# First FFN: the halo's group of columns takes 16 columns of each half too

## What was changed

In the first FFN the halo's group is 64 columns wide (HW = HN + 2 * HE): the 32 of the halo, then the first 16 of A, then the first 16 of B. The groups of A and B are columns 16 to 511 of each half, 496 wide. Every matmul of gate, up and down, silu, product and add of the first FFN has the new widths; the number of matmuls is the same. The narrow ones are 2112 (22 pairs x 4 x 16, and 44 blocks x 16), the wide ones 4224.

What goes with it:
- edge copies the 16 columns of a half out of xn into xnh, once for A (behind the halo's normalisation) and once for B (behind the last five of B's normalised blocks). The first H unit waits for both.
- the H unit of a down pair is followed by three adds instead of one: into h of A, into h of B, into hh.
- the squares of h on ScalarE, and the writing of h to memory on SyncE's queue, wait for the halo's adds of their blocks as well.
- the order of the first three pairs of the first slice: three units of A, and then B and H in turn for each pair.
- the scratch of the halo's silu has two buffers instead of four; the halo's product buffer grows within G, and the tails kept for the convolution's second half (ztail) now lie in G.

The second FFN, the mixer and everything after it are as before; the mixer's halo matmuls read the first 32 columns of xnh.

```
--- before.py
+++ after.py
@@ -14,6 +14,8 @@
 T = 1024
 TN = 512
 HN = 32
+HE = 16
+HW = HN + 2 * HE
 NDC = 16
 NFC = 44
 NCORES = 8
@@ -98,8 +100,10 @@
     js = list(range(SLICES[i][0] // 2, SLICES[i][1] // 2))
     xs = (A, H, B) if halo else (A, B)
     lead = 0 if i else 3 if halo else 2
-    for x in xs:
-        for j in js[:lead]:
+    for j in js[:lead]:
+        yield A, j
+    for j in js[:lead]:
+        for x in xs[:0:-1]:
             yield x, j
     for j in js[lead:]:
         for x in xs:
@@ -209,17 +213,17 @@
     h = sb("h", [128, 2, NDC, TN], F32)
     xn = sb("xn", [128, 2, NDC, TN], BF16)
     ring = sb("ring", [128, NS, 4096], BF16)
-    G = sb("G", [128, 16896], BF16)
+    G = sb("G", [128, 17408], BF16)
     hh = sb("hh", [128, NDC, HN], F32)
-    ztail = sb("ztail", [128, NDC, HN], BF16)
     tmp = sb("tmp", [128, 4, TN], F32)
     tmd = sb("tmd", [128, TN], F32)
-    tmph = sb("tmph", [128, 4, 2 * HN], F32)
+    tmph = sb("tmph", [128, 2, 2 * HW], F32)
     sq = sb("sq", [128, 4, TN], BF16)
     ident = sb("ident", [128, 128], BF16)
     rs = sb("rs", [128, 2, TN], F32)
     rstdh = sb("rstdh", [128, HN], F32)
-    xnh = sb("xnh", [128, NDC, HN], BF16)
+
+    xnh = sb("xnh", [128, NDC, HW], BF16)
     ones1 = sb("ones1", [128, 128], BF16)
     onesD = sb("onesD", [128, 128], BF16)
     onesF = sb("onesF", [128, 128], F32)
@@ -235,7 +239,8 @@
     ps = st.enter_context(nc.psum_tensor("ps", [128, 8, 512], F32))
 
     gbuf = G[:, 0:16384].rearrange("p (k x n) -> p k x n", x=2, n=TN)
-    gh = G[:, 16384:16896].rearrange("p (k n) -> p k n", n=HN)
+    gh = G[:, 16384:17408].rearrange("p (k n) -> p k n", n=HW)
+    ztail = G[:, 16896:17408].rearrange("p (k n) -> p k n", n=HN)
     bsB = G[:, 14336:16384].bitcast(F32).rearrange("p (g i) -> p g i", i=128)
     R1 = h[:, A, :, :]
     vtm = h[:, B, :, :].rearrange("p (t a) n -> p t (a n)", t=4)
@@ -265,7 +270,7 @@
     ev, at = marks.ev, marks.at
     banks = Slots("bank", 6, marks)
     tmps = Slots("tmp", 4, marks)
-    tmphs = Slots("tmph", 4, marks)
+    tmphs = Slots("tmph", 2, marks)
     sqs = Slots("sq", 4, marks)
     zts = Slots("zt", 2, marks)
 
@@ -294,6 +299,7 @@
     rstd_ok = sem("rstd_ok")
     xn_ok = sem("xn_ok")
     xnh_ok = sem("xnh_ok")
+    edge_ok = sem("edge_ok")
     gate_ok = sem("gate_ok")
     g_ok = sem("g_ok")
     h_ok = sem("h_ok")
@@ -408,6 +414,7 @@
 
         def ffn(s, nxt):
             halo = s == "f1"
+            lo = HE if halo else 0
             for i, (f0, f1) in enumerate(SLICES):
                 for n, (x, j) in enumerate(glu_units(i, halo)):
                     tg, wg = weight((s, "g", j))
@@ -415,9 +422,11 @@
                     if x == H:
                         if i == 0 and j == 0:
                             e.wait_ge(xnh_ok, at(xnh_ok, s))
+                            e.wait_ge(edge_ok, at(edge_ok, (s, A)))
+                            e.wait_ge(edge_ok, at(edge_ok, (s, B)))
                         b = bank((s, "h", j))
                         for c, (wt, fl) in enumerate(((wg, 0), (wg, 1), (wu, 0), (wu, 1))):
-                            ins = mms(ps[:, b, c * HN:(c + 1) * HN], lambda k: wt[:, k, fl * 128:(fl + 1) * 128],
+                            ins = mms(ps[:, b, c * HW:(c + 1) * HW], lambda k: wt[:, k, fl * 128:(fl + 1) * 128],
                                       lambda k: xnh[:, k, :], NDC, c == 0)
                         ins.then_inc(mm_ok, ev(mm_ok, (s, "h", j), [("w", tg), ("w", tu)]))
                         if i == 0 and j == 3:
@@ -428,7 +437,7 @@
                         for kind, t, wt in (("gate", tg, wg), ("up", tu, wu)):
                             use = (s, kind, x, f)
                             b = bank(use)
-                            mms(ps[:, b, :], lambda k: wt[:, k, fl * 128:(fl + 1) * 128], lambda k: xn[:, x, k, :],
+                            mms(ps[:, b, lo:], lambda k: wt[:, k, fl * 128:(fl + 1) * 128], lambda k: xn[:, x, k, lo:],
                                 NDC, True, (s, x) if f == 0 and kind == "gate" else None).then_inc(
                                 mm_ok, ev(mm_ok, use, [("w", t)]))
                             if i == 0 and x == A and kind == "gate" and f == (3 if s == "f1" else 0):
@@ -441,7 +450,7 @@
                             e.wait_ge(g_ok, at(g_ok, (s, H, f1 // 2 - 1)))
                         b = bank((s, "dh", i, q))
                         for l in range(2):
-                            ins = mms(ps[:, b, l * HN:(l + 1) * HN], lambda k: wt[:, k, l * 128:(l + 1) * 128],
+                            ins = mms(ps[:, b, l * HW:(l + 1) * HW], lambda k: wt[:, k, l * 128:(l + 1) * 128],
                                       lambda k: gh[:, k, :], nk, l == 0)
                         ins.then_inc(mm_ok, ev(mm_ok, (s, "dh", i, q), [("w", t)]))
                         continue
@@ -451,7 +460,7 @@
                         dc = 2 * q + l
                         use = (s, "down", i, x, dc)
                         b = bank(use)
-                        mms(ps[:, b, :], lambda k: wt[:, k, l * 128:(l + 1) * 128], lambda k: gbuf[:, k, x, :],
+                        mms(ps[:, b, lo:], lambda k: wt[:, k, l * 128:(l + 1) * 128], lambda k: gbuf[:, k, x, lo:],
                             nk).then_inc(mm_ok, ev(mm_ok, use, [("w", t)]))
                         if i == 2 and (x, dc) == (B, 6):
                             stat(nxt, A)
@@ -521,7 +530,7 @@
                 b = bank((p, "glu_h", c))
                 for n, wt in enumerate((wtb, wta)):
                     ins = mms(ps[:, b, n * HN:(n + 1) * HN], lambda k: wt[:, k, l * 128:(l + 1) * 128],
-                              lambda k: xnh[:, k, :], NDC, n == 0)
+                              lambda k: xnh[:, k, 0:HN], NDC, n == 0)
                 ins.then_inc(mm_ok, ev(mm_ok, (p, "glu_h", c), [("w", ta), ("w", tb_)]))
             if c - 1 in PE_CONV:
                 conv(p, c - 1)
@@ -663,7 +672,8 @@
             use = (s, "gate", x, f)
             i = tmp_take(use)
             e.wait_ge(mm_ok, at(mm_ok, use))
-            e.activation(tmp[:, i, :], ps[:, banks.where[use], :], AF.Silu).then_inc(
+            lo = HE if s == "f1" else 0
+            e.activation(tmp[:, i, lo:], ps[:, banks.where[use], lo:], AF.Silu).then_inc(
                 gate_ok, ev(gate_ok, use, [("bank", use)]))
 
         def ffn(s, nxt):
@@ -676,7 +686,7 @@
                         if freed:
                             e.wait_ge(freed[0], freed[1])
                         e.wait_ge(mm_ok, at(mm_ok, use))
-                        e.activation(tmph[:, k, :], ps[:, banks.where[use], 0:2 * HN], AF.Silu).then_inc(
+                        e.activation(tmph[:, k, :], ps[:, banks.where[use], 0:2 * HW], AF.Silu).then_inc(
                             gate_ok, ev(gate_ok, use))
                         continue
                     for fl in range(2):
@@ -695,6 +705,8 @@
                         square_h(nxt)
                 else:
                     for dc in (2 * q, 2 * q + 1):
+                        if halo:
+                            e.wait_ge(hh_ok, at(hh_ok, (s, 2, q)))
                         e.wait_ge(h_ok, at(h_ok, (s, 2, x, dc)))
                         square(nxt, x, dc)
                 if q == 7 and x == (H if halo else A):
@@ -866,15 +878,23 @@
             e.reciprocal(rstdh[:, :], rstdh[:, :]).then_inc(rstd_ok, ev(rstd_ok, (s, H)))
             e.wait_ge(rstd_ok, at(rstd_ok, (s, H)))
             for dc in range(NDC):
-                ins = e.scalar_tensor_tensor(xnh[:, dc, :], hh[:, dc, :], vecs[:, vi, dc:dc + 1], rstdh[:, :],
+                ins = e.scalar_tensor_tensor(xnh[:, dc, 0:HN], hh[:, dc, :], vecs[:, vi, dc:dc + 1], rstdh[:, :],
                                              ALU.mult, ALU.mult)
             ins.then_inc(xnh_ok, ev(xnh_ok, s))
+
+        def edge(s, x):
+
+            e.wait_ge(xn_ok, at(xn_ok, (s, x, NDC - 1)))
+            c0 = HN + x * HE
+            e.tensor_scalar(xnh[:, :, c0:c0 + HE], xn[:, x, :, 0:HE], 1.0, None, ALU.mult).then_inc(
+                edge_ok, ev(edge_ok, (s, x)))
 
         def product(s, x, f):
             gate, up = (s, "gate", x, f), (s, "up", x, f)
             e.wait_ge(gate_ok, at(gate_ok, gate))
             e.wait_ge(mm_ok, at(mm_ok, up))
-            e.tensor_tensor(gbuf[:, f % 16, x, :], tmp[:, tmps.where[gate], :], ps[:, banks.where[up], :],
+            lo = HE if s == "f1" else 0
+            e.tensor_tensor(gbuf[:, f % 16, x, lo:], tmp[:, tmps.where[gate], lo:], ps[:, banks.where[up], lo:],
                             ALU.mult).then_inc(g_ok, ev(g_ok, (s, x, f), [("bank", up), ("tmp", gate)]))
 
         def ffn(s, vi, nxt, vn):
@@ -886,8 +906,8 @@
                         e.wait_ge(gate_ok, at(gate_ok, use))
                         f = (2 * j) % 16
                         e.tensor_tensor(gh[:, f:f + 2, :],
-                                        tmph[:, tmphs.where[use], :].rearrange("p (k n) -> p k n", n=HN),
```

(20 more changed lines are left out.)

29 lines of the change are left out of this document (18 added, 11 removed).

## The computation

```
h = h + 0.5 * swiglu(rmsnorm(h, g1), w_gate, w_up, w_down)      # first FFN, D_FF = 5632
n = rmsnorm(h, g2);  z = n @ w_in
u_a, v_a, glu_a, glu_b, gate_a, gate_b = split(z)
y_a = spatial_gating(u_a, v_a) @ w_a_proj                        # blocks of 128 positions
y_b = conformer_conv(glu_a, glu_b) @ w_b_proj                    # causal, width 31
h = h + (sigmoid(gate_a) * y_a + sigmoid(gate_b) * y_b) @ w_out
h = h + 0.5 * swiglu(rmsnorm(h, g3), ...)                        # second FFN
h = h + sigmoid(rmsnorm(h, g4) @ w_ple_gate) * (p @ w_ple_proj)
out = rmsnorm(h, g5)

swiglu(x, wg, wu, wd) = (silu(x @ wg) * (x @ wu)) @ wd
```

## Where the time went without the edit

| | us |
|---|---|
| timed runs (2) | 3234.1 and 3834.77, median 3534.43 |
| profiled execution | 3233.46 |
| its span, slowest core (3) | 3231.9 |
| its other cores | 3223.7 to 3231.6 |
| TensorE busy, of the span | 3137.6 |
| VectorE, ScalarE, GpSimd busy | 1173.6, 515.1, 410.3 |
| granted TensorE clock, mean of the core | 0.991 |

### Its profile

One profiled execution on the slowest core, in us unless ns is written; L12 is line 12 of the kernel. 1 busy time (PEld: TensorE's weight loads), 2 busy tenths in 40 slices (PEclk: granted clock), 3 DMA queues, 4 the chain that ended last, 5 costly groups with the idle time before them and its releaser, 6 DMA issues.

```text
span 3231.9 us, 42337 instructions; the slowest of 8 cores (3223.7 to 3231.9 us)
## 1 busy us (share of the span) xinstructions
PE 3137.6 (97%) x16838; PEld 1452.9 (45%) x16838; DVE 1173.6 (36%) x1689; ACT 515.1 (16%) x1055; POOL 410.3 (13%) x483
## 2 busy tenths in 40 slices
PE   5999999999999999999999999999999999999996
PEld 1444444444444444444444444444444444444442
DVE  2211211121114898852498852251111111110467
ACT  2100000000012532030442021120000000000232
POOL 2000000000013131110041110230000000000432
PEclk9999999999999999999999999999999999999998
DMA  8434343344336568878759879834444444343432
GB/s 199 74 62 87 67 77 62 71 83 74 66 78 163 103 111 148 145 135 152 122 95 162 151 135 207 163 66 79 79 79 78 77 73 81 73 82 62 81 61 105
DMA packets 54850, 328.65 MB, mean 102 GB/s; under 512 B 7680, under 2 KB 7936, under 8 KB 18688
## 3 DMA queue, kind: packets, MB, share of 16 engines
q0 software_dynamic: 40880, 291.26, 51.1%
q1 hardware_dynamic: 13776, 34.68, 3.2%
HBM read 600.38 MB, written 16.78 MB: 191 GB/s over the span
## 4 chain that ended last, share of the span: by engine, by line
PE 94%; DVE 1%; SPq 1%; POOL 1%; DMA 1%; issue 1%; ACT 0%; POOLq 0%; DVEq 0%; ACTq 0%
PE ps L391 91%; PE ps L478 2%; SPq L1288 1%; DMA h<-xT 1%; POOL rs L1194 1%; DVE G L1134 1%; PE ps L397 0%; DVE xn L861 0%; DVE rs L856 0%; PE ps L549 0%; SPq L1285 0%; POOL rs L1211 0%; PE ps L485 0%; DVE h L925 0%; PE ps L488 0%
## 5 line engine op out<-in xcount | busy, mean ns | idle before, releaser
L391 PE MATMUL ps<-xn,ring 128*128 128x512 bf16 x8960 | 1968.4, 380 | 5.4 <-DVE xn L861 4.2
L391 PEld LDWEIGHTS ps<-xn,ring 128*128 128x128 bf16 x8960 | 874.7, 98 | 1063.4 <-issue 27.3
L391 PE MATMUL ps<-G,ring 128*128 128x512 bf16 (+1 forms) x4288 | 793.9, 346 | 0.0
L391 PEld LDWEIGHTS ps<-G,ring 128*128 128x128 bf16 x4288 | 367.9, 97 | 423.6 <-issue 1.1
L877 DVE TENSOR_TENSOR G<-tmp,ps 128x512 bf16<-128x512 f32 x176 | 120.9, 687 | 1072.7 <-PE ps L391 1067.0
L666 ACT ACTIVATE tmp<-ps 128x512 f32<-128x512 f32 x176 | 105.1, 597 | 1468.1 <-PE ps L391 1468.0
L925 DVE SCALAR_TENSOR_TENSOR h<-ps,h 128x512 f32<-128x512 f32 x192 | 132.5, 691 | 458.9 <-PE ps L391 458.9
L979 DVE SCALAR_TENSOR_TENSOR h<-xn,dww_sb,h 128x512 f32<-128x512 bf16 x300 | 225.0, 817 | 0.0
L979 DVE SCALAR_TENSOR_TENSOR h<-G,dww_sb,h 128x512 f32<-128x512 bf16 x300 | 223.3, 812 | 0.0
L1194 POOL TENSOR_TENSOR rs<-rs,sq 128x512 f32<-128x512 f32 x135 | 162.6, 1205 | 200.5 <-ACT sq L646 194.9
L646 ACT ACTIVATE sq<-h 128x512 bf16<-128x512 f32 x151 | 93.2, 627 | 230.0 <-DVE h L925 122.4
(11 more groups left out here) (106 smaller groups left out, 967.8 us busy)
## 6 DMA issues: line engine op xcount, KB each, us to landing
ring<-win POOLq DMA_DIRECT2D x96, 1024.0 KB, 10.3
ring<-f1g POOLq DMA_DIRECT2D x22, 1024.0 KB, 9.9
ring<-f1u POOLq DMA_DIRECT2D x22, 1024.0 KB, 11.3
ring<-f2g POOLq DMA_DIRECT2D x22, 1024.0 KB, 10.0
ring<-f2u POOLq DMA_DIRECT2D x22, 1024.0 KB, 11.8
ring<-f1d POOLq DMA_DIRECT2D x16, 1024.0 KB, 10.0
ring<-wa POOLq DMA_DIRECT2D x16, 1024.0 KB, 8.6
ring<-wb POOLq DMA_DIRECT2D x16, 1024.0 KB, 9.3
```

What stands on the lines that cost most here:

```text
L391: ins = e.matmul(out, lhs(k), rhs(k), start=(first and k == 0), stop=(k == nk - 1), skip_group_check=True)
```

## On the chip

The edit saved 0.55% of the run time.

The changed kernel's time is 0.9945 of the kernel before, 95% interval 0.9931 to 0.9959: 13 to 22 us less, 17.8 in the middle, where 15.2 was forecast. Its median is 3219.09 us over 18 runs (lowest 3214.61), against 3235.36 over 17 (lowest 3229.11). In some executions several cores, mostly those of one die, show a lower granted clock and take longer: the two medians hold all of these, the ratio only the mildest. The profiled execution took 3214.73 us, span 3213.2, against 3233.46 and 3231.9. The forecast, for a run like the profiled one, was 3218.

The account below looks back on a forecast made before the run. TensorE, busy 97% of the span, was taken as the bound. 26.7 (wide) - 8.4 (narrow) - 1.2 - 1.9 (stalls) = 15.2 us saved from 3233.5, giving 3218 us; range 3205 to 3238.

Parts of the forecast that it names:

- The wide matmuls: First FFN, 4224 matmuls 16 columns narrower: 28.2 us gained, 26.7 left after 1.5 lost where TensorE waits.
- The narrow matmuls: First FFN's halo group, 2112 matmuls going from 32 to 64 columns: 25.0 to 29.0 ns each, costing 8.4 us.
- Rival 1: Halo's narrow matmuls are at their floor: 25.0 ns gives 3210 us, 26.7 ns gives 3213; chance 0.17.
- Rival 2: Halo's narrow matmuls have an uncovered weight load: 38.3 ns each, 28.1 us cost, 3238 us in all; chance 0.05.
- The first-unit stall: First FFN's start: TensorE waits for VectorE's last normalised blocks of the second half, 1.2 us.
- The end stall: First FFN's end: squares 14 and 15 wait for the halo's adds, delaying the statistics matmul 1.9 us.
- What was called covered: After the FFN's end statistics matmul, 108 wide matmuls run beside a later VectorE, so their gain is lost.
- the prediction's own sign: Forecast fails if the 64-column pace isn't near 29 ns, or TensorE idles at a place called covered.
- The two copies: Copies of the halves' edges into the halo's input: covered, with 13 us to spare; uncovered, each under 1 us.
- the 48 small adds: Extra VectorE adds in the halo's down groups, 0.21 us each, 10 us in all: counted at nothing.
- the spill: DMAs on SyncE's queue wait for the halo's adds: later by under 1 us each, counted at nothing.
- Rival 4: The two new stalls grow because each lets the clock fall: 3223 us with both; chance 0.12.

Follow-up runs that it names:

- Experiment 1: Changed kernel with the halves' gate, up and down matmuls, silu and product 512 columns wide again: 931.77 us between the first FFN's two statistics matmuls, against 905.25.
- experiment 2: Changed kernel with the halo's group 32 columns wide again in gate, up and down: 896.43 us between the first FFN's two statistics matmuls, against 905.25.
- experiment 5: Changed kernel with VectorE normalising half B's last five blocks ahead of product f = 5: 903.98 us in three cores, six-core median 904.1, against 905.25.

## Review

### Why the prediction was right, and where it missed

**The wide matmuls.** 28.2 us less 1.5 lost at the two places where TensorE waits in any case. Experiment 1 has 26.5 for the 26.7 that were to be left. Right, including that the first 112 and the last 108 don't count: stretch 1 holds only the 4004 between.

**The narrow matmuls.** 29.0 ns taken, 29.1 measured; 8.4 us taken, 8.8 measured in experiment 2. The line through 128 and 512 columns was the right row to go by. Rival 1 (the floor) holds to about 54 columns and so misses at 64. Rival 2 (an uncovered weight load, 38.3 ns) is out at every width.

**The first-unit stall.** 1.2 taken, 1.27 measured by the cores that agree, 1.1 by the median (experiment 5).

**The end stall.** 1.9 taken, 1.65 us of idle time measured. The order of the chain was right, and the sums took the time reckoned (0.83 us behind the first square, 2.45 for both). The halo's adds took less: they end 1.12 us after A's last add begins (981.67 to 982.79), where 1.34 was reckoned.

**Stretch 1 in all:** 15.2 forecast, 14.87 measured; from the parts, 26.5 - 8.8 - 1.3 - 1.65 = 14.75.

**What was called covered.** This is the step that missed: the second half's down products at the end were said to lose their gain, no more, since VectorE is the later one there. Stretch 2 became 0.82 us longer. TensorE's idle time in it went from 4.79 to 6.32, by 1.53, where the gain that was to be lost is 0.72 (108 x 6.67 ns). The prediction took VectorE's own work there as fixed; on core 0 it took 1.04 us more. By the prediction's own sign, idle time at a place that it called covered, this step failed. The two copies, the 48 small adds, the two buffers and the spill behaved as said: nothing waits on them in the profile.

**The clock.** Rival 4 needed each new stall to lower the clock. The pair of matmuls behind the 1.65 us wait took 1.10, as the pair without a wait did; behind the 6.32 us wait it took 2.05, where on core 0 it had taken 1.71 and on the core of the earlier trace rows 2.05. The new stalls cost their own length.

**The total.** 3218 was forecast for a run like the profiled one, which took 3214.73. The parts come to 14.9 less 0.8, 14.1, and the rest of the 17 to 18 measured is the start, of which the forecast did not speak: it goes with the changed kernel, for a reason that stays open. That the median, 3219.09, lies so near 3218 is luck, as it holds the longer executions too.

### What to carry to other kernels

Before moving columns from a wide matmul to a narrow one, find the narrow one's pace from start to start: as long as it is at its floor (25 ns here, up to some 54 columns) the columns are free in it and save their full time in the wide ones, and past it the move is worth nothing. Then look for the chains that end just in time beside the matmuls that get shorter or change places: the chain beside the statistics matmul had no idle time behind it in the profile before, and one more wait in it made a stall of 1.65. A prediction that calls an engine the later one should ask as well whether its own work stays as long. Differences of one or two microseconds in a run of 3200 are read between two fixed instructions of the profile, not from the times.

### What the runs showed of the hardware

VectorE's normalised block, which reads h and rs, takes 0.68 us where GpSimd has no sum beside it (five in 3.40). In stretch 2 the first group, of three, takes 2.06 us or 3.40, by the moment at which GpSimd's sum begins. Before, on core 0, the group starts at 1014.05 and the sum 1.79 us later; after, 1.67 us later:

```profile
1014.05 2.06 DVE L861 SCALAR_TENSOR_TENSOR xn<-h,vecs_sb,rs 128x512 bf16<-128x512 f32 x3
...
1015.84 1.29 POOL L1194 TENSOR_TENSOR rs<-rs,sq 128x512 f32<-128x512 f32 x1
```

```profile
992.93 3.40 DVE L873 SCALAR_TENSOR_TENSOR xn<-h,vecs_sb,rs 128x512 bf16<-128x512 f32 x3
...
994.60 1.17 POOL L1222 TENSOR_TENSOR rs<-rs,sq 128x512 f32<-128x512 f32 x1
```

In experiment 1 (512 columns) the sum begins 1.82 us after the group, which takes 2.06; with 504 columns it is 1.73 and 3.46. GpSimd issues a weight load right ahead of that sum, 9.81 us behind the statistics matmul before and 9.57 after, and it needs the tile that TensorE gives back with the 36th matmul: 36 x 215.8 ns and 36 x 209.2 differ by the same 0.24. So a tenth of a microsecond in when the sum begins decides over 1.34 us of VectorE's first group. The second group gives back some of it, 2.96 in place of 3.27, and the six together take 1.04 more. The Trainium skill (SBUF — State Buffer, "SBUF: two separate sides") says that an operation of VectorE with two inputs from on-chip memory and one of GpSimd that reads it exclude each other for a whole instruction, the first to start holding the port. The rows show the loss, and that it moves to another group when the groups are cut otherwise; they don't show which of the two holds what.
